# Gated linear attention, preparation in steps of two token tiles: logarithms of both tiles together, forward scan reading the state products in PSUM

### What does this kernel compute?

```
log_a = log_sigmoid(lowrank @ w2 + b) / 16
def step(state, inp):                    # one chunk of 64 tokens
    qi, ki, vi, gi = inp
    b = cumsum(gi, axis=1)
    b_last = b[:, -1]
    q_dec = qi * exp(b)
    k_inv = ki * exp(-b)
    scores = where(tril, q_dec @ k_inv.T, 0)
    o = scores @ vi + q_dec @ state
    k_to_end = ki * exp(b_last[:, None] - b)
    new_state = state * exp(b_last)[..., None] + k_to_end.T @ vi
    return new_state, o
```

### What was edited?

The pipeline goes in `KT // 2 + 1` steps of two tiles. `log_gate` is split: `raise_logits` (absolute value and exponential) is done for each of the two tiles before that step's `exponentials`, and the logarithms of both come last in the step. `az` and `ps_z` get two places. `decays` signals `ps_b` and `ps_k` apart. On VectorE `copy_states` goes: `advance` reads the products in `ps_s`, and one copy moves the backward halves of both chunks. `RING` becomes 6.

```diff
-        lr_in = [core.sem(f"gla_x_in{b}") for b in range(4)]
+        lr_in = [core.sem(f"gla_x_in{b}") for b in range(6)]
...
-            RING = 4
+            RING = 6
...
-            az = s2("az", [P, 2 * HK])
+            az = s2("az", [P, 2, 2 * HK])
...
+            ps_z = c2.enter_context(nc.psum_tensor("gla_ps_z", [P, 2, BANK], F32))
...
-            STEPS = KT + 3
+            STEPS = KT // 2 + 1
...
                     def gate_logits(i):
                         pe.wait_ge(lr_copied, i + 1)
-                        if i >= 1:
-                            pe.wait_ge(g_ready, i)
+                        if i >= 2:
+                            pe.wait_ge(g_ready, i - 1)
...
                     def decays(i):
                         pe.wait_ge(g_ready, i + 1)
                         if i >= 1:
-                            pe.wait_ge(exp_done, i)
+                            pe.wait_ge(exp_b_done, i)
...
+                        last.then_inc(b_done, 1)
+                        if i >= 1:
+                            pe.wait_ge(exp_done, i)
+                        for d in range(2):
                             last = nc.tensor.matmul(ps_k[:, d * HK:(d + 1) * HK], after[:, d], x[:, d * HK:(d + 1) * HK],
                                                     start=True, stop=True)
-                        last.then_inc(b_done, 1)
+                        last.then_inc(k_done, 1)
...
+                    turn_lr(0)
                     for n in range(STEPS):
...
+                        c, i = 2 * n, 2 * n - 2
+                        if c < KT:
+                            gate_logits(c)
+                            turn_lr(c + 1)
+                        if i >= 0:
+                            decays(i)
+                        if i >= 2:
+                            chunk_states(i - 1)
+                        if i >= 0:
+                            turn_qk(i)
+                        if c < KT:
+                            gate_logits(c + 1)
+                        if i >= 0:
+                            decays(i + 1)
...
+                            chunk_states(i)
+                            turn_qk(i + 1)
+                        if c + 2 < KT:
+                            turn_lr(c + 2)
+                    chunk_states(KT - 1)
...
+                        for j in range(2):
+                            if c < KT:
+                                raise_logits(c + j)
+                            if i >= 0:
+                                exponentials(i + j)
+                        if c < KT:
+                            log_gate(c)
+                            log_gate(c + 1)
...
+                    def advance(i, s):
+                        if i == 0 and s == 0:
+                            ch.mark(V.tensor_copy(state[:, 0, 0, 0], ps_s[:, 0, 0]))
+                            return
+                        t0, s0 = order_f[2 * i + s - 1]
+                        ch.settle()
+                        for c in range(2):
+                            ch.mark(V.scalar_tensor_tensor(state[:, i, s, 0, c], state[:, t0, s0, 0, c],
+                                                           decay[:, i, s, 0, c:c + 1], ps_s[:, s, 0, c],
+                                                           ALU.mult, ALU.add))
+
+                    def states(i):
                         dve.wait_ge(ds_done, i + 1)
+                        dve.wait_ge(qk_used, i + 1)
                         for s in range(2):
-                            last = V.tensor_copy(state[:, i, s], ps_s[:, s])
-                        last.then_inc(ds_copied, 1)
...
+                            advance(i, s)
+                        V.tensor_copy(state[:, i, :, 1], ps_s[:, :, 1]).then_inc(ds_copied, 1)
+
+                    copy_lr(0)
                     for n in range(STEPS):
...
+                        if c < KT:
+                            copy_lr(c + 1)
+                        if i >= 2:
+                            states(i - 1)
+                        if i >= 0:
+                            decayed(i)
+                            states(i)
+                            decayed(i + 1)
+                        if c + 2 < KT:
+                            copy_lr(c + 2)
+                        if c < KT:
+                            gate(c)
+                            gate(c + 1)
+                    states(KT - 1)
```

More of the change, by code:

```diff
@@ L1149, in gated_linear_attention @@
         z_done = core.sem("gla_z_done")
+        raised = core.sem("gla_raised")
         ln_done = core.sem("gla_ln_done")
         g_ready = core.sem("gla_g_ready")
[L1152 to L1153 removed]
+        b_done, k_done = core.sem("gla_b_done"), core.sem("gla_k_done")
+        exp_b_done, exp_done = core.sem("gla_exp_b_done"), core.sem("gla_exp_done")
         ke_ready = core.sem("gla_ke_ready")
@@ L1223, in gate_logits @@
                         pe.wait_ge(lr_copied, i + 1)
-                        if i >= 1:
-                            pe.wait_ge(g_ready, i)
+                        if i >= 2:
+                            pe.wait_ge(g_ready, i - 1)
                         for d in range(2):
-                            last = nc.tensor.matmul(ps_z[:, d * HK:(d + 1) * HK], lrT[:, d, :], w2[:, d, :],
+                            last = nc.tensor.matmul(ps_z[:, i % 2, d * HK:(d + 1) * HK], lrT[:, d, :], w2[:, d, :],
                                                     start=True, stop=True)
@@ L1237, in decays @@
                             for c in range(2):
-                                nc.tensor.matmul(ps_b[:, (2 * d + c) * P:(2 * d + c + 1) * P],
-                                                 x[:, d * HK + c * P:d * HK + (c + 1) * P], incl[:], start=True, stop=True)
+                                last = nc.tensor.matmul(ps_b[:, (2 * d + c) * P:(2 * d + c + 1) * P],
+                                                        x[:, d * HK + c * P:d * HK + (c + 1) * P], incl[:],
+                                                        start=True, stop=True)
+                        last.then_inc(b_done, 1)
+                        if i >= 1:
+                            pe.wait_ge(exp_done, i)
+                        for d in range(2):
                             last = nc.tensor.matmul(ps_k[:, d * HK:(d + 1) * HK], after[:, d], x[:, d * HK:(d + 1) * HK],
                                                     start=True, stop=True)
-                        last.then_inc(b_done, 1)
+                        last.then_inc(k_done, 1)
                     def turn_qk(i):
@@ L1266, in _ @@
                     pe.wait_ge(small_in, 48)
+                    turn_lr(0)
                     for n in range(STEPS):
[L1268 to L1276, removed]
-                                pe.wait_ge(v_in, 16)
-                            chunk_states(n - 3)
+                        c, i = 2 * n, 2 * n - 2
[12 more added lines that the diff above has]
+                            decays(i + 1)
+                            if i == 0:
+                                pe.wait_ge(v_in, 16)
+                            chunk_states(i)
[3 more added lines that the diff above has]
+                    chunk_states(KT - 1)
                 @block.scalar
@@ L1282, in _, with raise_logits @@
                     ch = Chain(act, acts)
-                    def log_gate(i):
[L1285 to L1290, removed]
+                    def raise_logits(i):
+                        act.wait_ge(z_done, i + 1)
+                        if i >= 2:
+                            act.wait_ge(g_ready, i - 1)
+                        ch.link(nc.scalar.activation(az[:, i % 2], ps_z[:, i % 2], ACT.Abs))
+                        nc.scalar.activation(az[:, i % 2], az[:, i % 2], ACT.Exp, scale=-1.0).then_inc(raised, 1)
+                    def log_gate(i):
+                        act.wait_ge(raised, i + 1)
+                        nc.scalar.activation(az[:, i % 2], az[:, i % 2], ACT.Ln, bias=1.0).then_inc(ln_done, 1)
                     def exponentials(i):
@@ L1298, in exponentials @@
                         nc.scalar.activation(flat(eb[:, b]), ps_b[:], ACT.Exp, scale=1.0 / GLA_TAU)
-                        nc.scalar.activation(flat(enb[:, b]), ps_b[:], ACT.Exp, scale=-1.0 / GLA_TAU)
+                        nc.scalar.activation(flat(enb[:, b]), ps_b[:], ACT.Exp, scale=-1.0 / GLA_TAU) \
+                            .then_inc(exp_b_done, 1)
+                        act.wait_ge(k_done, i + 1)
                         nc.scalar.activation(ek[:, b].rearrange("p d n -> p (d n)"), ps_k[:], ACT.Exp,
@@ L1324, in gate @@
                         if i >= 2:
-                            dve.wait_ge(b_done, i - 1)
-                        V.scalar_tensor_tensor(gates[:, i % 2], ps_z[:], 0.0, az[:], ALU.min, ALU.subtract).then_inc(g_ready, 1)
+                            dve.wait_ge(k_done, i - 1)
+                        V.scalar_tensor_tensor(gates[:, i % 2], ps_z[:, i % 2], 0.0, az[:, i % 2], ALU.min, ALU.subtract).then_inc(g_ready, 1)
```

(4 more changed lines are left out.)

11 lines of the change are left out of this document (5 added, 6 removed).

### Where does the old version spend its time?

How to read it: one execution, slowest core, us unless ns; L and a number is a source line. 1 busy time by engine, 2 the same in 40 slices (tenths; PEclk the granted TensorE clock), 3 DMA queues, 4 the chain that set the end, 5 groups by cost and what they waited for, 6 DMA issues and landing times. The chain is left out here.

```text
span 3617.3 us, 40931 instructions
## 1 busy us (share of the span) xinstructions
PE 3028.4 (84%) x14804; PEld 2179.4 (60%) x14804; DVE 1754.7 (49%) x2675; ACT 1283.5 (35%) x1705; POOL 289.2 (8%) x416
## 2 busy tenths in 40 slices
PE   4999978967888999997689798888898895877781
PEld 3888926755666888885667587644566782332230
DVE  4111047856578888885745412155555453111112
ACT  5101015547316777774545411132333310100011
POOL 0000030000101000000100000031000101111112
PEclk7999788988988999998899899998999997999996
DMA  4322079111438999996531222300002538999995
GB/s 184 98 73 85 29 271 407 47 42 43 129 114 353 407 406 404 406 405 243 187 83 29 70 82 70 110 17 4 1 1 76 184 114 349 420 420 421 417 384 197
DMA packets 193641, 703.75 MB, mean 195 GB/s; under 512 B 30410, under 2 KB 61533, under 8 KB 143075
## 3 DMA queue, kind: packets, MB, share of 16 engines
q1 hardware_dynamic: 146564, 583.01, 41.9%
q0 software_dynamic: 23040, 67.14, 4.9%
q10 hardware_dynamic: 23904, 51.82, 3.7%
HBM read 588.20 MB, written 130.47 MB: 199 GB/s over the span
## 5 line engine op out<-in xcount | busy, mean ns | idle before, releaser
L368 DVE TENSOR_TENSOR exp_w_low<-exp_raw,exp_w_high 128x2048 fp32r<-128x2048 f32 x192 | 437.1, 2290 | 71.8 <-ACT exp_w_high L2258 71.8
L2258 ACT CAST exp_w_high<-exp_raw 128x2048 fp32r<-128x2048 f32 x192 | 366.6, 1911 | 127.7 <-PE exp_ps_y L2230 58.0
L2501 PE MATMUL exp_ps_g<-exp_gu,exp_xT 128*64 128x512 f32 x1024 | 264.2, 675 | 89.7 <-DMA exp_gu<-in_exp_w 84.5
L2501 PEld LDWEIGHTS exp_ps_g<-exp_gu,exp_xT 128*64 128x64 f32 x1024 | 87.2, 154 | 246.3 <-issue 214.8
L2204 PE MATMUL exp_ps_g<-exp_w_low,exp_xT_high 128*128 128x512 f32 x512 | 206.6, 404 | 5.7 <-DVE exp_xT_low L368 5.7
L2205 PE MATMUL exp_ps_g<-exp_w_high,exp_xT_low 128*128 128x512 f32 x512 | 203.6, 398 | 0.0
L2206 PE MATMUL exp_ps_g<-exp_w_high,exp_xT_high 128*128 128x512 f32 x512 | 203.2, 397 | 0.0
L376 PE MATMUL inproj_ps<-inproj_w_high,h1T_low 128*128 128x512 f32 (+1 forms) x528 | 203.1, 385 | 0.0
L377 PE MATMUL inproj_ps<-inproj_w_high,h1T_high 128*128 128x512 f32 (+1 forms) x528 | 203.1, 385 | 0.0
L375 PE MATMUL inproj_ps<-inproj_w_low,h1T_high 128*128 128x512 f32 (+1 forms) x528 | 202.9, 384 | 0.0
L2599 DVE TENSOR_TENSOR exp_h<-exp_sg,exp_ps_g 128x256 f32<-128x256 f32 x32 | 19.6, 611 | 340.6 <-ACT exp_sg L2555 340.6
(11 more groups left out here) (555 smaller groups left out, 6777.9 us busy)
## 6 DMA issues: line engine op xcount, KB each, us to landing
exp_gu<-in_exp_w SPq DMA_DIRECT2D x64, 2048.0 KB, 29.7
exp_raw<-in_expert_w_gate SPq DMA_DIRECT2D x64, 1024.0 KB, 6.8
exp_raw<-in_expert_w_up SPq DMA_DIRECT2D x64, 1024.0 KB, 7.4
exp_raw<-in_expert_w_down SPq DMA_DIRECT2D x64, 1024.0 KB, 7.7
exp_dn<-in_exp_w SPq DMA_DIRECT2D x32, 2048.0 KB, 27.6
scratch_y<-da_zero SPq DMA_DIRECT2D x1, 32256.0 KB
dap_ada_slab<-in_w_ada SPq DMA_DIRECT2D x16, 1024.0 KB, 7.7
scratch_y<-exp_y ACTq DMA_DIRECT2D x32, 512.0 KB, 8.6
```

The costliest lines, as they stand in the source:

```text
L368: return nc.vector.tensor_tensor(low, x, high.bitcast(F32), ALU.subtract)
L2258: nc.scalar.copy(w_h[:, c], raw[:, b]).then_inc(w_high, 1)
L2501: last = nc.tensor.matmul(ps_g[side(e)], xT[:, m.par, k, side(e)], gu[:, m.buf, :, e, k, :], start=(k == 0), stop=(k == KD - 1))
```

### How long did it take before?

| | us |
|---|---|
| median of 3 runs (lowest, highest) | 3618.86 (3617.94, 3627.18) |
| the profiled execution, its own time | 3619.07 |
| its span in the trace | 3617.3 |
| the preparation stage in the trace, from POOL's first fill to the first work of the next stage | 797.75 to 889.09, 91.3 |

### What was expected?

ScalarE was the floor at 5.99 us a tile, VectorE 0.4 below; after the change a ring of waits would bound. A 1.9 us gain and 8.1 us of clock falls gave +6.2 us, 3625.3; range 3614 to 3632.

### Faster or slower?

Run time stayed within half a per cent, up by 0.17%.

The changed kernel takes 3625.59 us in the median of 20 runs, beside 3619.4 us for the kernel before in 20 runs on the same chips: a ratio of 1.0017, with a 95% interval of 1.001 to 1.0024. That is +6.2 us, inside what the prediction called no change. The two profiled executions span 3617.3 us before and 3625.3 us after.

A forecast was written before the change was run, and what follows sets the result against it.

The forecast's parts named there:

- no change: Whole kernel: a difference from the kernel before within 0.3%, 10.9 us, can't be told; chance 0.74.
- slack: ScalarE, off the ring: the 1.28 us saved twice per pair go into 1.7 us of slack.
- `advance` from PSUM: VectorE's forward scan: 349 ns each, as from SBUF; bounds 290 and 417 ns.
- The ring: Mid-stage waits between VectorE and TensorE through `chunk_states`, from gate to gate: 14.0 us a two-tile step, 7.0 a tile.
- tile pitch near 7: Mid-stage sign that the forecast is right: about 7 us per tile; a pitch near 5 would show it wrong.
- The clock: TensorE, idle 4.3 us three times in mid-stage, then falls to half clock: 2.7 us each, three times 8.1 us.
- slower rival: Mid-stage: each fall covers the way to `chunk_states`, a fourth comes before `gate(2)`; +13.3 us, 3632; chance 0.18.
- Start and end: Stage's first gates and tail: `gate(2)` at 829.5, end at 886.7 including 2 for small gaps, a gain of 1.9 us.
- The sum: Whole kernel: -1.9 + 8.1 = +6.2 us on 3619.07, so 3625.3 us.
- the one by which falls cost nothing: Rival on TensorE's clock: falls lie in the idle itself or end with it; -1.9 us, 3617; chance 0.20.
- The row at 20.36: Trace of the kernel before: a fall said to be over after 3.4 us, cited for falls costing nothing.
- The faster one: Rival: ScalarE stays the bound, ring closes within 9.4 us, ten loads leave the path; -13 us, 3606; chance 0.08.

The follow-up runs named there:

- experiment 3: Changed kernel with each tile's logarithm right behind its own exponentials, so ScalarE loads tables 21 times again: 3624.7 us, ratio 1.0021 to the kernel before.
- experiment 7: Kernel of experiment 6 with each logarithm right behind its tile's `raise_logits`, ten table loads more: 3612.99 us, ratio 0.9981 to the kernel before.
- experiment 2: Changed kernel with three unread 512-column products added in TensorE's idle stretch of each step but the first and last: 3615.09 us, ratio 0.999.
- experiment 5: Kernel before, in single-tile steps, with only the forward scan changed to read products in PSUM and one copy for backward halves: 3616.48 us, ratio 0.9984.
- experiment 6: Changed kernel reordered on each engine, finished tiles' work ahead of the next pair's, next `turn_qk` at the step's end: 3605.87 us, ratio 0.9963.
- experiment 1: Changed kernel with a pair's second `chunk_states` moved to its own step's end and its `states` ahead of `copy_lr`: 3614.66 us, ratio 0.9986.

### Why was the prediction right?

- **ScalarE.** Eleven loads as forecast. That their saving would go into slack is shown by experiment 3. By the Trainium skill, page "ScalarE: Activation LUTs", section "What ACT_TABLE_LOAD costs", ten switches at 2.66 us would be an estimated 26.6 us. The runs show less: where the loads lay nearer the path, in experiment 7, the stage grew by 7.8 us with the clock's part in it, and the load's own rows stay at 1283 ns.
- **`advance` from PSUM.** Taken 349 ns, measured 345, and 342 in the old order. The Trainium skill's "VectorE: DVE Perf Modes", section on the TRN2 errata, would have made it slower than the SBUF form at 349; the trace doesn't agree.
- **The ring.** Walked 14.0 us, and 13.9 measured where the clock held (experiment 2). The waits stand where they were named: VectorE at the first `advance`, TensorE at the first `gate_logits`, 4.25, 4.25 and 4.05 us idle at the ends of the three rings where 4.3 were walked. The sign "tile pitch near 7" is that of the walk alone; with the falls, as the sum itself had them, the pitch is 49.40 / 6 = 8.2 us.
- **The clock.** The walked step is 14.0 us, or 13.65 for the last, which has no `copy_lr`. The steps measured exceed it by 1.5, 3.1 and 3.1 us. Three falls of 2.7 were priced, for the idle stretches at the ends of the three rings. The work behind these lies in the second step, in the third and in the tail. The first two cost the 3.1 us each. In the tail TensorE takes 4.67 us from `decays` to the end of `chunk_states`, where at the full clock of experiment 2 it takes 3.05, so 1.6: together 7.8 for 8.1. The 1.5 of the first step is a fourth fall, behind the gap before `gate(2)`, which the prediction left to its slower rival. The range given for one fall, 1.5 to 3.8, holds all four.
- **Start and end.** The third gate was 1.1 us earlier than walked. The loads that moved ahead delayed nothing: TensorE resumed with the third tile 15.5 us after the stage's start, before 15.4. From the last gate at 877.77 to the end it took 15.9 us, where 13.5 were walked: 1.6 are the fall, which leaves 0.8 for the small gaps that were given 2. So the stage's end, forecast at 886.7 + 8.1 = 894.8, came at 893.68 with two errors of 1.2 us that cancel, four falls of 9.3 us in all for 8.1 and the gaps of 0.8 for 2.
- **The sum.** Forecast +6.2, measured +6.2. Of this the stage's end accounts for 5.1, so 1.1 comes from elsewhere in the span, where the prediction had no term: the mechanism is shown, the agreement to a tenth is luck. In the two profiled executions 3 us lie behind the stage; why is open. In experiment 5 the rest of the span grew by 4.2 us while the stage shrank by 1.6, so it doesn't follow the stage.

Of the rivals, the one by which falls cost nothing is refuted by experiment 2. The row at 20.36 doesn't speak for it, as the prediction has it: in that trace TensorE resumes at 24.77, and its clock is at half from 25.56 to 28.97 us, wholly behind the idle stretch. The slower rival was right about the fourth fall and wrong about its price: 9.3 us for four, not 15.2. The faster one named its condition rightly, that VectorE must not wait for `chunk_states`: experiment 6 cuts that wait to 2.9 us, and gains about what was priced, 13 us. But there no single engine is the bound (28.84, 28.76 and 27.82 of 33.79 us), and the ten loads are worth some 7 us, with the clock's part (experiment 7): that the figures agree is chance.

### What carries over to other kernels?

A saving on the busiest engine is worth only what lies between it and the next ring of waits: here ten table loads bought nothing, and up to 7 us, with the clock's part, once the order was mended. So after each change of a step's size, walk the ring in the order of every queue, from one gate to the next, and put the work of finished tiles ahead of the next pair's. An idle stretch of TensorE can cost twice, by its length and by the half clock behind it. Work that nobody needs, put into it, gained 10 us here; an order that put needed work there and shortened the ring gained 20.

### What was not expected of the hardware?

The clock also fell after short stops of TensorE: in experiment 1 after two of 1.76 and 1.37 us, and in experiment 2 after one of 1.52 us, where the engine had been busy with the added products right ahead of it. One step later in experiment 2 it stopped for 1.51 us in the same place, and the clock held. In experiment 6 it held at 1.00 through 33.79 us in which TensorE was busy 85%. In mid-stage a fall lasted 6.82 or 3.41 us, and which of the two came wasn't to be told ahead. What decides between a fall and none in these stretches stays open.

A fall cost somewhat under half of its length. Those of 6.82 and 6.83 us made their steps 3.1 us longer, those of 3.41 us 1.5 to 1.6. TensorE was busy throughout with work of the ring, at half clock, and so lost half of each stretch, 3.4 or 1.7 us.
